# GLA's chunk in a new order, the low-rank gate's weight parts in one stationary tile, and the last output tiles by blocks

### Which function is being tuned?

```python
h = rmsnorm(x, g_mix)
z = h @ w_in                      # 1024 -> u | q | k | v | r | a_low(16) | gate_s5 | gate_gla
y5 = s5_mixer(u)                  # 32 groups, complex diagonal states
o5 = gelu(y5) * sigmoid(gelu(y5) @ w_s5_glu)
glog = log_sigmoid(a_low @ w_gate_up + b_gate) / 16
# GLA, 4 heads, dk 64, dv 128, per chunk:
#   b = cumsum(glog); o = (q * exp(b)) @ S + (att(q, k, b) masked) @ v
#   S = exp(b_last) * S + (k * exp(b_last - b))^T @ v
og = rmsnorm_per_head(o) * g_gla_norm * silu(r)
m = sigmoid(gate_s5) * (o5 @ w_s5_br) + sigmoid(gate_gla) * (og @ w_gla_br)
x = x + m @ w_out
x = x + relu(rmsnorm(x) * g_ffn @ w_ff1) ** 2 @ w_ff2     # 1024 -> 4096 -> 1024
y = rmsnorm(x) * g_final
```

### What was edited?

GLA's chunk is issued as keys, filler, sums, levels, diagonal, state outputs, filler, own outputs, filler, where it was keys, levels, diagonal, filler, sums, filler, outputs, filler. The level matmuls leave out the last stationary columns, which no mask keeps. The banks of keys, sums and outputs move, and what reads them follows. The low-rank gate's high and low weight parts lie in rows 0 to 15 and 32 to 47 of one stationary tile of 48 columns; its second factor has the same rows twice. The last four output tiles of the second half go block by block, with sums, root and scaling per block and stores from SyncE. The two small state stores are issued earlier.

```diff
@@ -113,7 +116,7 @@
 
 
 B_JOBS = [("gs", m) for m in range(1, 8)] + [("r", m) for m in range(4)]
-B_EACH = [[(3, 1, 1), (3, 1, 2)] * (CHUNKS // 2), [(4, 2, 2)] * CHUNKS + [(2, 0, 0)]]
+B_EACH = [[(1, 3, 1), (1, 3, 2)] * (CHUNKS // 2), [(2, 4, 2)] * CHUNKS + [(0, 2, 0)]]
 C_JOBS = [("gg", m) for m in range(1, 8)]
...
@@ -204,6 +207,10 @@
 NORM_HALF = [0, 0, 1, 0, 1, 1]
 SUM_BASE = [sum(NB[h] for h in NORM_HALF[:n]) for n in range(len(NORM_HALF) + 1)]
 
+
+LAST = KT_D - RING
+LAST_SUM = [3, 7, 4]
+
 NORM_USED = [{"ffn": 0, "y": 6}, {"ffn": 12}]
 
...
@@ -483,6 +491,18 @@
                             "o p n -> p (o n)")).then_inc(w_landed[s % RAW], 16)
 
 
+            half = HALVES - 1
+            for b, (c0, cn) in enumerate(BLK[half]):
+                for k in range(0, KT_D, RING):
+                    sp.wait_ge(y_ready, KT_D + 2 * b + k // RING + 1)
+                    y = fv(X_HI[half] + k * W, RING * W).rearrange("p (k n) -> p k n", n=W)
+                    own = min(cn, N - c0)
+                    out = [yT[h, :, k * N:(k + RING) * N].rearrange("p (k n) -> p k n", n=N) for h in range(HALVES)]
+                    sp.dma_start(out[half][:, :, c0:c0 + own], y[:, :, c0:c0 + own]).then_inc(y_stored, 16)
+                    if own < cn:
+                        sp.dma_start(out[0][:, :, TP:N], y[:, :, N:W]).then_inc(y_stored, 16)
+
+
         @block.gpsimd
         def _(pool):
...
@@ -646,7 +666,7 @@
                 pe.wait_ge(mul_ready, n + 1)
                 pe.wait_ge(o_read, n)
                 for t in range(2):
-                    last = pe.transpose(ps[0:L, 4, 256 + t * P:256 + (t + 1) * P],
+                    last = pe.transpose(ps[0:L, 4 + t, 256:256 + P],
                                         fv(SIDE[half] + S_DE[c % 2] + DE_K + t * L, L), ident[:, :])
                 last.then_inc(kht_done, 1)
 
@@ -659,8 +679,9 @@
                         rows, t = rows_of(h)
                         col, at = l * 128 + t * (L // 2), de + l * 256 + t * L
                         right = fa[rows, at:at + L].rearrange("p (b two s) -> p b two s", two=2, s=LEVELS[l])[:, :, 1, :]
-                        last = pe.matmul(ps[0:L, 2 * (col // 512) + h % 2, col % 512:col % 512 + L // 2],
-                                         fa[rows, at:at + L], right, start=True, stop=True)
+
+                        last = pe.matmul(ps[0:L - LEVELS[l], 2 * (col // 512) + h % 2, col % 512:col % 512 + L // 2],
+                                         fa[rows, at:at + L - LEVELS[l]], right, start=True, stop=True)
                     if l == 3:
                         last.then_inc(level_a_done, 1)
                 q, k = qk_chunk(half, 0, c, L), qk_chunk(half, 2, c, L)
@@ -669,17 +690,38 @@
                     rows, t = rows_of(h)
                     last = pe.matmul(ps[0:L, 4 + h % 2, t * L:t * L + L], k[rows, t, :], q[rows, t, :],
                                      start=True, stop=True)
+                if dec:
+                    last.then_inc(level_done, 1)
+
+
+            def gla_states(half, c):
+                pe.wait_ge(s_ready, half * CHUNKS + c + 1)
+                for h in range(HEADS):
+                    rows, t = rows_of(h)
+                    qq = SIDE[half] + S_DE[c % 2] + DE_Q + t * C
+                    last = pe.matmul(ps[:, 2 + h, 384:512], fa[rows, qq:qq + C], gla_s[rows, c % 2, t, :],
+                                     start=True, stop=False)
                 last.then_inc(level_done, 1)
+
+
+            def gla_own(half, c):
+                n, vt = half * CHUNKS + c, v_chunk(half, c)
+                pe.wait_ge(att_ready, n + 1)
+                pe.wait_ge(s_ready, n + 2)
+                for h in range(HEADS):
+                    slot = SIDE[half] + S_ATT + (2 * (h % 2) + h // 2) * C
+                    last = pe.matmul(ps[:, 2 + h, 384:512], fv(slot, C), fv(vt + h * DV, DV), start=False, stop=True)
+                last.then_inc(o_done, 1)
+
 
             def gla_sums(half, c):
                 n = half * CHUNKS + c
                 pe.wait_ge(kht_ready, n + 1)
-                pe.wait_ge(att_ready, n + 1)
                 vt = v_chunk(half, c)
                 for h in range(HEADS):
                     rows, t = rows_of(h)
                     kk = h * DK
-                    last = pe.matmul(ps[rows, 5, 256 + t * DV:256 + (t + 1) * DV], khT[:, kk:kk + DK],
+                    last = pe.matmul(ps[rows, 4 + t, 256:256 + DV], khT[:, kk:kk + DK],
                                      fv(vt + h * DV, DV), start=True, stop=True)
                 last.then_inc(sup_done, 1)
 
@@ -693,17 +735,12 @@
                                          fa[0:QT, E_VTS + h * DV:E_VTS + (h + 1) * DV], start=True, stop=True)
                 last.then_inc(sup_done, 1)
 
-            def gla_outs(half, c):
-                dec = c == CHUNKS
-                L, n, de = QT if dec else C, half * CHUNKS + c, SIDE[half] + S_DE[c % 2]
-                pe.wait_ge(att_ready, n + 1)
-                if dec:
-                    pe.wait_ge(s0_landed, 32)
-                else:
-                    pe.wait_ge(s_ready, half * CHUNKS + c + 2)
-                vt = v_chunk(half, c)
-                if dec:
-                    pe.wait_ge(qm_ready, 1)
+
+            def gla_dec_outs(half):
+                L, vt = QT, v_chunk(half, CHUNKS)
+                pe.wait_ge(att_ready, half * CHUNKS + CHUNKS + 1)
+                pe.wait_ge(s0_landed, 32)
+                pe.wait_ge(qm_ready, 1)
 
                 def out(h):
                     t = h // 2
@@ -711,15 +748,11 @@
 
 
                 for t in range(2):
-                    for s in range(QS if dec else 1):
+                    for s in range(QS):
                         for h in (2 * t, 2 * t + 1):
                             rows, _ = rows_of(h)
-                            if dec:
-                                qm, s0 = SIDE[half] + S_QM + (t * QS + s) * QT, SIDE[half] + S_S0 + (s * 2 + t) * DV
-                                pe.matmul(out(h), fa[rows, qm:qm + QT], fa[rows, s0:s0 + DV], start=(s == 0), stop=False)
-                            else:
-                                qq = de + DE_Q + t * L
-                                pe.matmul(out(h), fa[rows, qq:qq + L], gla_s[rows, c % 2, t, :], start=True, stop=False)
+                            qm, s0 = SIDE[half] + S_QM + (t * QS + s) * QT, SIDE[half] + S_S0 + (s * 2 + t) * DV
+                            pe.matmul(out(h), fa[rows, qm:qm + QT], fa[rows, s0:s0 + DV], start=(s == 0), stop=False)
                     for h in (2 * t, 2 * t + 1):
                         slot = SIDE[half] + S_ATT + (2 * (h % 2) + t) * L
                         last = pe.matmul(out(h), fa[0:L, slot:slot + L], fa[0:L, vt + h * DV:vt + (h + 1) * DV],
@@ -785,8 +818,47 @@
                     if between and m == 1:
                         between()
 
+
+            def last_sums(half, b):
+                n, (c0, cn) = NORM[half]["y"], BLK[half][b]
+                out = ps[:, LAST_SUM[b], 0:cn]
+                pe.wait_ge(ssum_ready, n + b + 1)
+                pe.matmul(out, ones[:, :], ft(half, WORK[half])[:, c0:c0 + cn], start=True, stop=False)
+                pe.wait_ge(last_sq, RING * (b + 1))
+                pe.matmul(out, ones[:, :], ft(half, WORK[half], KT_D - 1)[:, c0:c0 + cn], start=False, stop=True
+                          ).then_inc(ms_done, 1)
+
+
+            def ff_last(half):
+                g, hb = FF_GROUPS - 1, X_LO[half]
+                hi, lo = (lambda k: rt(half, hb, k)), (lambda k: rt(half, hb, 4 + k))
+                pe.wait_ge(hidden_split, (half + 1) * FF_GROUPS * 4)
+                for m in range(LAST):
+                    set_free(half, m % 2, "ff", ff_set(g, "down") + m // 2)
+                    product(half, m % 2, [(m % RING, half * ITERS + IT_FF + ff_it(g, "down") + m // RING)], hi, lo)
+                for s in range(2):
+                    set_free(half, s, "ff", ff_set(g, "down") + LAST // 2)
+                pe.wait_ge(ms_read, SUM_BASE[NORM[half]["ffn"] + 1])
+                for b, (c0, cn) in enumerate(BLK[half]):
+                    for x in range(RING):
+                        if b == 0:
+                            pe.wait_ge(w_split[x], half * ITERS + IT_FF + ff_it(g, "down") + 2)
+                        elif b == 2:
+                            pe.wait_ge(last_read, x + 1)
+                            if x == LAST_SUM[0]:
+                                pe.wait_ge(ms_read, SUM_BASE[NORM[half]["y"]] + 1)
+                        out = ps[:, (RING * b + x) % 8, 0:cn]
+                        for q in range(4):
+                            last = three(out, w_hi[:, x, q * P:(q + 1) * P], w_lo[:, x, q * P:(q + 1) * P],
+                                         hi(q)[:, c0:c0 + cn], lo(q)[:, c0:c0 + cn], q == 0, q == 3)
+                        last.then_inc(last_done, 1)
+                        if b and x == 1:
+                            last_sums(half, b - 1)
```

(163 more changed lines are left out.)

### What does the profiler show before the change?

The page is one execution under the profiler, slowest core; times in us unless marked ns, Lnnn a source line. Parts: engine busy times, 40 slices in busy tenths (PEclk is TensorE's granted clock), DMA queues, the critical chain, the costliest instruction groups (busy, mean ns, idle before and its releaser), DMA issues.

```text
span 2954.0 us, 41118 instructions
## 1 busy us (share of the span) xinstructions
PE 2870.8 (97%) x16340; PEld 2564.1 (87%) x16340; DVE 1333.1 (45%) x2312; ACT 498.3 (17%) x733; POOL 1168.9 (40%) x917
## 2 busy tenths in 40 slices
PE   5999999999999999999999999999999999999997
PEld 4777887778788888888899999989999999999996
DVE  6754646563433332333723454874534223332334
ACT  3222231421100000001222222232121000000001
POOL 3432432444444444444434332234444443434441
PEclk9999999999999999999999999999999999999998
DMA  3232235531111111113113232454211111111112
GB/s 134 87 124 72 69 100 168 193 98 53 47 47 47 49 46 46 49 46 107 49 45 124 64 85 80 156 174 138 85 40 52 46 47 48 46 45 47 47 44 75
DMA packets 120970, 230.23 MB, mean 78 GB/s; under 512 B 15328, under 2 KB 40688, under 8 KB 120688
## 3 DMA queue, kind: packets, MB, share of 16 engines
q1 hardware_dynamic: 72864, 138.77, 15.4%
q10 hardware_dynamic: 47952, 89.20, 9.4%
HBM read 183.84 MB, written 44.09 MB: 77 GB/s over the span
## 4 chain that ended last, share of the span: by engine, by line
PE 94%; DVE 2%; DMA 1%; ACT 1%; ACTq 1%; DVEq 1%; issue 1%; SPq 0%
PE ps L514 29%; PE ps L516 29%; PE ps L515 29%; PE ps L662 2%; PE ps L725 1%; DVE f_m L1456 1%; PE ps L750 1%; PE ps L735 1%; PE ps L566 0%; PE ps L722 0%; DVE f_h L1456 0%; PE ps L752 0%; DMA s_constants<-f_m 0%; ACTq L1007 0%; PE ps L682 0%
## 5 line engine op out<-in xcount | busy, mean ns | idle before, releaser
L496 POOL TENSOR_TENSOR w_hi<-w_raw,zero 128x512 fp32r<-128x512 f32 x456 | 533.5, 1170 | 1673.3 <-PE ps L516 1651.4
L514 PE MATMUL ps<-r_h,w_hi 128*128 128x352 f32 (+1 forms) x2352 | 819.2, 348 | 13.1 <-DVE r_h L1456 7.0
L516 PE MATMUL ps<-r_h,w_lo 128*128 128x352 f32 (+1 forms) x2352 | 817.2, 347 | 0.0
L515 PE MATMUL ps<-r_o,w_hi 128*128 128x352 f32 (+1 forms) x1968 | 681.0, 346 | 0.0
L498 POOL TENSOR_TENSOR w_lo<-w_raw,w_hi 128x512 fp32r<-128x512 f32 x456 | 637.1, 1397 | 64.8
L514 PE MATMUL ps<-r_z,w_hi 128*128 128x352 f32 (+1 forms) x1440 | 518.8, 360 | 9.5 <-ACT f_m L1021 3.8
L516 PE MATMUL ps<-r_z,w_lo 128*128 128x352 f32 (+1 forms) x1440 | 516.1, 358 | 0.0
L515 PE MATMUL ps<-r_h,w_hi 128*128 128x512 f32 (+1 forms) x1352 | 500.4, 370 | 0.0
L514 PEld LDWEIGHTS ps<-r_h,w_hi 128*128 128x128 f32 x2352 | 443.6, 189 | 52.4 <-issue 17.1
L516 PEld LDWEIGHTS ps<-r_h,w_lo 128*128 128x128 f32 x2352 | 443.4, 189 | 32.5
L515 PE MATMUL ps<-r_m,w_hi 128*128 128x352 f32 (+1 forms) x1240 | 421.2, 340 | 0.0
(11 more groups left out here) (315 smaller groups left out, 2510.5 us busy)
## 6 DMA issues: line engine op xcount, KB each, us to landing
w_raw<-wpack SPq DMA_DIRECT2D x456, 256.0 KB, 2.6
f_z<-s_constants ACTq DMA_DIRECT2D x16, 514.0 KB, 3.9
f_h<-s_constants ACTq DMA_DIRECT2D x16, 514.0 KB, 3.9
gate_s_scratch<-f_m ACTq DMA_DIRECT2D x8, 528.0 KB, 3.4
gate_gla_scratch<-f_m ACTq DMA_DIRECT2D x8, 528.0 KB, 3.5
f_o<-gate_gla_scratch SPq DMA_DIRECT2D x8, 528.0 KB, 5.7
f_z<-gate_s_scratch SPq DMA_DIRECT2D x8, 528.0 KB, 5.2
f_o<-xT ACTq DMA_DIRECT2D x4, 1040.0 KB, 8.0
```

Of the source, the lines that this page charges most:

```text
L496: pool.tensor_tensor(w_hi[:, s, :], raw, zero[:, :].to_broadcast([P, WB]), ALU.subtract)
L514: pe.matmul(out, wh, h, start=first, stop=False)
L515: pe.matmul(out, wh, l, start=False, stop=False)
L516: return pe.matmul(out, wl, h, start=False, stop=last)
```

### How long did it take before?

| | |
|---|---|
| time, median of 3 | 2956.63 us (2956.53 to 2962.43) |
| profiled execution, its time / span | 2955.76 us / 2954.0 us |
| PE (matmul) busy | 2870.8 us, 97% |
| PEld (weight load) busy | 2564.1 us, 87% |
| DVE (VectorE) | 1333.1 us, 45% |
| ACT (ScalarE) | 498.3 us, 17% |
| POOL (GpSimd) | 1168.9 us, 40% |
| granted TensorE clock, mean | 0.989 |
| chain that ended last | PE 94%, DVE 2% |

### What did the forecast say?

TensorE, busy 97% of the span, was taken to set the pace, with other engines setting the time only behind the last product: 2956.6 - 10.5 (tail) - 7.5 (gate) - 7 (GLA) = 2931.6 us; prediction 2932, range 2925 to 2941.

### What happened to the run time?

The changed kernel took 2919.05 us (median of 4 runs, 2914.75 to 2922.65), the kernel before 2956.58 us (median of 4, 2953.86 to 2962.43). The profiled execution took 2914.75 us, its span is 2913.0 us.

A forecast was written before the change was run, and what follows sets the result against it.

The forecast's parts named there:

- a shorter end: Tail after the last product, done by blocks of 352 columns: net gain about 10.5 us.
- a shorter low-rank gate: Low-rank gate on TensorE: one matmul of three goes, 16 of 512 columns and 24 of 352, together 7.5 us off.
- shorter chunks of GLA: GLA's level and output matmuls on TensorE: 5 to 12 us less over 16 chunks, taken as 7.
- setting them side by side: GLA's outputs, alternating between 64 and 128 rows: 1.6 us for 16 instead of 1.95 when side by side.
- the level matmuls with fewer stationary columns: GLA's 56 level instructions a chunk, 3.2 us: one stationary column of seven goes, saving up to 0.4 us.
- The costs ahead of the last product: Before the last product: some 2.4 us of extra sums and a bubble of about 1.4 us for banks VectorE must read.
- Behind the last product: Add, sums, root, scalings and stores of the last block's third: about 12 us, where 26.4 us followed the product's start.
- the path from the last product to the last sums: Tail, right behind the last product: 0.8 us estimated for the add, with one third of it left there.
- storing: Very end of the kernel: 3 us estimated for issue and landing of the last stores.
- The strongest way to the other side: Each GLA chunk waits about 1.7 us, 27 over 16, and the tail gains nothing: 2976 us; slower by over 0.2%: 0.02.

### Why was the prediction wrong?

The side was right: it forecast 25 us less, 2931.6, by a shorter end (10.5), a shorter low-rank gate (7.5) and shorter chunks of GLA (7). Measured were 37.5 us less, 2919.05. The main cause is GLA's chunk, which gave 20 us: with GLA's part of the change alone the kernel before took 2931.59 instead of 2956.4 us, and with that part alone taken out of the changed kernel it took 2943.9 instead of 2919.05; of each of these differences 20 us lie in the two GLA stretches. The step that failed is the term for GLA, 7 us where 20 came. Two terms were missing, a cost of 5.5 us at the start and some 8.6 us that go in part with the granted clock, and the end gave 3.6 us less than forecast: 13.0 - 5.5 + 8.6 - 3.6 are the 12.5 us by which the forecast was off. The misses partly cancelled, which was luck.

**GLA: right mechanism, size off by a factor of three.** The forecast saw that the outputs alternated between matmuls of 64 rows and of 128 and gave 0.35 us a chunk for setting them side by side, beside up to 0.4 us for the level matmuls with fewer stationary columns, and took 7 us for 16 chunks. A chunk lasts 22.4 us instead of 23.7, 1.27 us less (1.24 in the second half). It was not asked what the same alternation costs everywhere else in the chunk. Before, a chunk changes the shape of the stationary tile eight times: transposes (128x128) to levels (64x128), to dense (128x128), to sums (128x64), to dense, and four times in the outputs. After, it does so three times. The trace charges each edge a little: two transposes took 0.31 us in front of levels and 0.14 in front of a dense piece, the diagonal's eight instructions 0.59 in front of a dense piece and 0.50 in front of state outputs, the 16 output instructions 1.95 alternating and 1.35 sorted, 72 dense ones 17.07 and 16.94. With only the outputs alternated again, so four more changes, a chunk took 0.78 us more and the kernel 2933.57 us: 0.2 us a change on average. Five changes fewer at 0.2 us are 1.0 us, and with all stationary columns put back the levels took 3.18 us instead of 2.90. The two make the 1.27 us, with no wait in them. Neither the banks nor the turns between float32 and fp32r explain it: with the outputs alternated in the new banks they took the old 1.96 us, and there are as many turns before as after. The Trainium skill says in "TensorEngine Tiling (Array Packing)", section Tiling Modes, that changing the tiling mode, not just the tile, drains TensorE; the traces agree that a change costs TensorE time, 0.2 us here; that this time is a drain is shown by no trace.

**The low-rank gate: right.** One matmul of three left out was forecast at 7.5 us; the two stretches are 3.7 and 3.8 us shorter. 48 or 16 stationary columns run at the pitch of the moving 512 or 352.

**The end: right mechanism, 6.9 us instead of 10.5.** The costs ahead of the last product were well sized, 4.1 us against 3.8: four sums, and a pause of 1.6 us for banks that VectorE still reads. Behind the last product 12 us were forecast and 15.5 came. The first missed term is the path from the last product to the last sums, 0.8 us forecast, for the add alone, and 2.8 measured: the add has ended at 2898.41, but ScalarE is still at the root of the block before, its second table load at 2897.45 and its exponential at 2898.74, and squares the last two tiles only from 2899.15 to 2900.02; VectorE adds the squares, and the sums start at 2900.30. The second is storing, 3 us forecast and 4.6 measured, from the last scaling's end at 2908.4 to 2913.0. With the last tiles, norm and stores put back as before the kernel took 2927.84 us, and 25.7 us from the last product to the end. That variant keeps the two small state stores at their early place and is 5.9 us longer in this stretch, so some 1.0 of the 6.9 us goes with those stores, which the forecast did not price.

**A cost that the forecast did not have: 5.5 us at the start.** The gate's second factor is now loaded twice, and the two issues stand on ScalarE's queue ahead of the first exponential. They take 2.54 us, the exponential starts at 12.52 instead of 9.85, and the small VectorE operations behind it now meet GpSimd's weight splits: one that took 0.17 us takes 0.91 and ends at 13.67, when GpSimd's 12.61 + 1.04 has ended, the next but one takes 1.25 instead of 0.17 and ends at 15.07, with GpSimd's 13.79 + 1.26. The squares queue behind all this, and the first row sum starts at 32.9 instead of 27.4 us: 2.7 us for the later exponential, 2.8 for the slower VectorE operations. With only these loads issued later it started at 27.2 us and the kernel took 2915.21, 3.8 us less. The Trainium skill describes this in "SBUF — State Buffer", section SBUF: two separate sides: the port pair that VectorE (in a two-port mode, or with two inputs in SBUF) and GpSimd share is an exclusive lock, held for a whole instruction by whichever starts first, not a split of bandwidth. The paired starts and ends agree.

**A gain that the forecast did not have, in part the granted clock.** GLA 20.0, gate 7.5 and end 6.9 less 5.5 at the start are 28.9 us; 8.6 of the 37.5 are left. Between the two profiles the time at 1.2 GHz ahead of the end covers the rest: 44 us before, 17 after, a little under half of which is lost each time. The mean granted clock of the four runs of the changed kernel was 0.991 to 0.995, that of 15 runs of the kernel before 0.987 to 0.990, and within the changed kernel the run at 0.995 took 2914.75 us and the one at 0.991 2922.65. But the profile after is that of the fastest run. Worked out from the mean clocks, with the profiles' time at 1.2 GHz at the end taken off, the four runs of the changed kernel had about 17, 29, 35 and 41 us ahead of the end, and a run of the kernel before at 0.989 about 42. By this estimate, good to some 3 us for each run, the clock gives about 5 of the 8.6 us of the medians, and the others are not placed. Why the clock was granted more is open. GLA's new order by itself is not the cause, for with it alone the four runs had 0.989 to 0.990 and the profile 37 us at 1.2 GHz in busy stretches; the profiles of the variants had 24 to 38. One small part is seen: the five profiles whose first row sum starts at 33 us have no time at 1.2 GHz ahead of 115 us, the three that start at 27 us have 3 to 10 us. No single part of the change brings the rest back in these runs.

The strongest way to the other side, a wait for masks or state in each chunk, did not show: in none of the 16 chunks was TensorE idle ahead of the outputs.

### What carries over to other kernels?

Count how often TensorE's instruction stream changes the shape of the stationary tile, all edges to the dense work included, and sort small matmuls by shape: here each change cost 0.2 us on average, 16 chunks times five changes were 16 us, and no wait or idle row showed them, only the times from start to start. Where an issue or a load is moved to a new place, look at what that queue had to do next: two small loads ahead of one exponential set the first row sum back by 5.5 us, and the kernel was 3.8 us faster without them there. Before a block-wise end is costed, write down the order of each engine's queue; here the root of the block before stood in front of the squares that everything waited for. Where runs of one kernel differ by 8 us, compare stretches of the traces and the mean clock of all runs, not the profile of the fastest alone.

### What did the runs show of the hardware?

- A float32 level instruction with 64 moving columns and 64 stationary rows takes 49 ns with 96 or 112 stationary columns and 56 ns with 127 or 128, start to start; the level that stands first, behind the sums, takes 47 ns with 64 columns and 62 with 128. Narrower stationary tiles help these small matmuls, by much less than their width.
- An fp32r matmul of 512 moving columns keeps its 0.23 us with 16 or 48 stationary columns: the gate's stretches shrank by 3.7 and 3.8 us, the 16 and 24 matmuls left out (24 of 352 columns at 0.16 us).
- TensorE falls to 1.2 GHz in the middle of a kernel that keeps it 97% busy, and in much the same places: in all eight profiles at about 160 us for 10 to 14 us, where it had turned from dense work to S5's kernel of matmuls with 32 moving columns, and in seven of eight it falls again between 509 and 528 us, at the end of S5. At 1.2 GHz dense matmuls of 512 columns start 0.43 us apart instead of 0.23. One kernel's runs differ by 8 us with it, more than several of the effects sought here; the stretches of the trace, with that time taken off, agreed within some tenths of a us.
